# The last feed-forward's gate and up products computed by seven products of quarter blocks

## What was changed

Twenty of the 22 hidden tiles are taken in ten pairs, for gate and for up: 20 pairs. A pair is a 2 x 2 block matrix (two tiles, two halves of the 1024 input features), and the tokens are a 2 x 2 block matrix as well (two halves of the features, 256 early and 256 late tokens). Strassen's form in Winograd's variant makes the four result blocks from seven products of quarter blocks. Four sums of weight blocks are made for each pair, S1 and S3 on VectorE and S2 and S4 on GpSimd; A11, A12 and A22 are used as they are. Four sums of token blocks are made once. The sums of the results are made partly by accumulating in PSUM on a bank that has been copied out, partly by VectorE. The hidden tiles are kept for eight tiles at a time, and the down product is cut into three parts of 8, 8 and 6 tiles, each added to X; the products run in the order part a, down a, part b, down b, part c, down c. Tiles 0 and 1 stay as before. The weights are stored in another order in memory, and some semaphores are merged.

```diff
+def _products():
+    order = [("A11", 0), ("A12", 0)]
+    for p in range(NPAIRS):
+        order += [("S1", p), ("S2", p), ("S4", p)]
+        order += [("A11", p + 1)] * (p + 1 < NPAIRS) + [("S3", p)]
+        order += [("A12", p + 1)] * (p + 1 < NPAIRS) + [("A22", p)]
+    return order
...
+PARTS = ((0, 22), (22, 50), (50, 70))
+PART_TILES = ((0, 8), (8, 16), (16, 22))
...
+        BANK_A, BANK_B, BANK_C = (0, 5), 1, (4, 7)
...
+        def moving(kind):
+            return {"A11": (XH[:, 0:4, EARLY], XL[:, 0:4, EARLY]), "A12": (XH[:, 4:8, EARLY], XL[:, 4:8, EARLY]),
+                    "S4": (XH[:, 4:8, LATE], XL[:, 4:8, LATE]), "S1": (TH[:, 0], TL[:, 0]), "S2": (TH[:, 1], TL[:, 1]),
+                    "S3": (TH[:, 2], TL[:, 2]), "A22": (TH[:, 3], TL[:, 3])}[kind]
+        def product_bank(kind, p):
+            return BANK_B if kind == "A12" else (BANK_C if kind in ("S1", "S4") else BANK_A)[p % 2]
...
+            def sums_of(p):
+                w = SRAW[p % 2]
+                a11, a12 = w[:, 0, 0:S], w[:, 0, S:2 * S]
+                pool.wait_ge(sem(f"sraw{p % 2}0"), 16 * (p // 2 + 1))
+                if p:
+                    pool.wait_ge(*low_made("S2", p - 1))
+                pool.wait_ge(sem("s_dve"), 2 * p + 1)
+                pool.tensor_tensor(SB[:, 1, :], SB[:, 0, :], a11, ALU.subtract).then_inc(sem("s_made"), 1)
+                if p:
+                    pool.wait_ge(*low_made("S4", p - 1))
+                pool.wait_ge(sem("s_made"), 2 * p + 1)
+                pool.tensor_tensor(SB[:, 2, :], a12, SB[:, 1, :], ALU.subtract).then_inc(sem("s_made"), 1)
+            def token_sums():
+                pool.wait_ge(sem("normed"), NDB[6] + 4)
+                pool.tensor_tensor(T1[:], YA[:, :, LATE], YA[:, :, EARLY], ALU.subtract).then_inc(sem("pool_tokens"), 1)
+                pool.wait_ge(sem("high_tokens"), 1)
+                pool.tensor_tensor(TL[:, 0], T1[:], TH[:, 0].bitcast(F32), ALU.subtract).then_inc(sem("pool_tokens"), 1)
+                pool.wait_ge(sem("split_lo"), SPLIT_TB[7])
+                pool.tensor_tensor(T4, YC[:, :, EARLY], YC[:, :, LATE], ALU.subtract).then_inc(sem("pool_tokens"), 1)
+                pool.wait_ge(sem("pool_tokens"), 3)
+                pool.tensor_tensor(T4, T4, T1[:], ALU.add).then_inc(sem("pool_tokens"), 1)
...
+            def ffn_by_pairs(k):
+                unrooted(k, (0, 1))
+                all_released()
+                behind(k, FIRST["up3"] + 2, (2, 3))
+                def product(s):
+                    kind, p = PRODUCTS[s]
+                    v, h = divmod(s, 2)
+                    pe.wait_ge(*low_made(kind, p))
+                    if kind == "A11" and p == 0:
+                        pe.wait_ge(sem("unrooted_copied"), 5)
...
+                    elif kind == "S2":
+                        pe.wait_ge(sem("p1_copied"), p + 1)
+                    elif kind == "S4":
+                        pe.wait_ge(sem("p5_copied"), p + 1)
+                    elif kind == "S3":
+                        pe.wait_ge(sem("u_copied"), p + 1)
+                    elif kind == "A22":
+                        pe.wait_ge(sem("c22_made"), p + 1)
+                    if p == 0 and kind in ("S1", "S2", "S3", "A22"):
+                        pe.wait_ge(*{"S1": (sem("pool_tokens"), 2), "S2": (sem("dve_tokens"), 2), "S3": (sem("dve_tokens"), 4),
+                                     "A22": (sem("dve_tokens"), 5)}[kind])
+                    w = v_chunk(2, v) % 3
+                    hi, lo = half_of(HI[w], h), half_of(LO[w], h)
+                    xh, xl = moving(kind)
+                    bank = PS[:, product_bank(kind, p), EARLY]
+                    opens = kind in ("A11", "A12", "S1")
+                    for t in range(4):
+                        a, z = hi[:, t * P:(t + 1) * P], lo[:, t * P:(t + 1) * P]
+                        mm(bank, a, xh[:, t, :], start=opens and t == 0, stop=False, skip_group_check=True)
+                        mm(bank, a, xl[:, t, :], start=False, stop=False, skip_group_check=True)
+                        ins = mm(bank, z, xh[:, t, :], start=False, stop=t == 3, skip_group_check=True)
+                    ins.then_inc(sem("chunk_used" if h else "half_done"), 1)
+                def down_blocks(part, m, blocks):
+                    t0, t1 = PART_TILES[part]
+                    w = chunk(FIRST[f"d{PART_NAMES[part]}3"] + m, 0, 0)
+                    ins = split_product(PS[:, 2 + m % 2, :], w, blocks, blocks, (HH, HL), first=blocks[0] == 0,
+                                        last=blocks[-1] == t1 - t0 - 1)
+                    if blocks[-1] == t1 - t0 - 1:
+                        used(ins)
...
+                for part in range(2):
+                    for s in range(2 * PARTS[part][0], 2 * PARTS[part][1]):
+                        product(s)
+                    pe.wait_ge(sem("hid_lo"), 2 * FT + PART_TILES[part][1] - 1)
+                    down_free(part, 0)
+                    down_blocks(part, 0, range(7))
+                    pe.wait_ge(sem("hid_lo"), 2 * FT + PART_TILES[part][1])
+                    down_blocks(part, 0, range(7, 8))
+                    for m in range(1, DT):
+                        down_free(part, m)
+                        down_blocks(part, m, range(8))
...
-            ffn(2, 6)
+            ffn_by_pairs(6)
...
+            def after_product(s):
+                kind, p = PRODUCTS[s]
+                bank = PS[:, product_bank(kind, p), EARLY]
+                if kind == "A11":
+                    act.wait_ge(*product_done(kind, p))
+                    if p:
+                        act.wait_ge(sem("c11_made"), p)
+                    A(P1C, bank, ACT.Copy).then_inc(sem("p1_copied"), 1)
+                elif kind == "S1":
+                    act.wait_ge(*product_done(kind, p))
+                    if p:
+                        act.wait_ge(sem("c22_made"), p)
+                    A(P5C, bank, ACT.Copy).then_inc(sem("p5_copied"), 1)
+                elif kind == "S2":
+                    act.wait_ge(*product_done(kind, p))
+                    if p:
+                        act.wait_ge(sem("c12_made"), p)
+                    A(UC, bank, ACT.Copy).then_inc(sem("u_copied"), 1)
...
+            def forms_lo(n_v, halves=(0, 1)):
+                n = v_chunk(2, n_v)
+                if TOGETHER[n_v] and 0 in halves:
+                    v.wait_ge(sem("hi_ready"), n + 1)
+                    V.tensor_tensor(LO[n % 3][:], both_forms(n_v), HI[n % 3][:].bitcast(F32), ALU.subtract)\
+                        .then_inc(sem("lo_ready"), 1)
+                elif not TOGETHER[n_v]:
+                    for h in halves:
+                        kind, p = PRODUCTS[2 * n_v + h]
+                        v.wait_ge(*high_made(kind, p))
+                        V.tensor_tensor(half_of(LO[n % 3], h), form(kind, p), half_of(HI[n % 3], h).bitcast(F32),
+                                        ALU.subtract).then_inc(sem("lo_ready" if h else "lo_half"), 1)
...
+            def first_sum(p):
+                if p:
+                    v.wait_ge(*low_made("S1", p - 1))
+                v.wait_ge(sem(f"sraw{p % 2}1"), 16 * (p // 2 + 1))
+                V.tensor_tensor(SB[:, 0, :], SRAW[p % 2][:, 1, 0:S], SRAW[p % 2][:, 1, S:2 * S], ALU.add)\
+                    .then_inc(sem("s_dve"), 1)
+            def third_sum(p):
+                if p:
+                    v.wait_ge(*low_made("S3", p - 1))
+                v.wait_ge(sem(f"sraw{p % 2}0"), 16 * (p // 2 + 1))
+                v.wait_ge(sem(f"sraw{p % 2}1"), 16 * (p // 2 + 1))
+                V.tensor_tensor(SB[:, 3, :], SRAW[p % 2][:, 0, 0:S], SRAW[p % 2][:, 1, 0:S], ALU.subtract)\
+                    .then_inc(sem("s_dve"), 1)
...
+            def second_tokens():
+                link(V.tensor_tensor(DSHIFT, MOD[:, 6 * DT + 4:6 * DT + 8], MOD[:, 6 * DT:6 * DT + 4], ALU.subtract))
+                v.wait_ge(sem("pool_tokens"), 1)
+                for t in range(4):
+                    c = 6 * DT + 4 + t
+                    ins = V.scalar_tensor_tensor(out=T2[:, t, :], in0=YC[:, t, LATE], scalar=MOD[:, c:c + 1],
+                                                 in1=T1[:, t, :], op0=ALU.add, op1=ALU.subtract)
+                ins.then_inc(sem("dve_tokens"), 1)
+            def third_tokens():
+                v.wait_ge(sem("pool_tokens"), 3)
+                for t in range(4):
+                    ins = V.scalar_tensor_tensor(out=T3[:, t, :], in0=YC[:, t, LATE], scalar=DSHIFT[:, t:t + 1],
+                                                 in1=YA[:, t, LATE], op0=ALU.add, op1=ALU.subtract)
+                ins.then_inc(sem("dve_tokens"), 1)
...
+            def after_product(s):
+                kind, p = PRODUCTS[s]
+                bank = PS[:, product_bank(kind, p), EARLY]
+                dst = H if p % 2 else G
+                if kind == "A12":
+                    v.wait_ge(*product_done(kind, p))
+                    v.wait_ge(sem("p1_copied"), p + 1)
```

(139 more changed lines are left out.)

261 lines of the change are left out of this document (231 added, 30 removed).

## What the kernel has to compute

```python
def modulate(x, g, shift, scale):
    return rms_norm(x, g) * (1 + scale[:, None, :]) + shift[:, None, :]

def swiglu(h, w1, w3, w2):
    return (jax.nn.silu(h @ w1) * (h @ w3)) @ w2

def second_block(x, c, ..., ffn2_w1, ffn2_w3, ffn2_w2):
    ...
        x = x + mod[:, 1, 2][:, None, :] * y
        h = modulate(x, norm_g[l, 2], mod[:, 2, 0], mod[:, 2, 1])
        x = x + 0.5 * mod[:, 2, 2][:, None, :] * swiglu(h, ffn2_w1[l], ffn2_w3[l], ffn2_w2[l])
    return x
```

## Where the time went without the edit

| what | value |
|---|---|
| time, median of three runs | 1868.12 us (1867.55 to 1869.95) |
| span of the profiled execution | 1863.9 us |
| TensorE busy | 1855.8 us (100%), 8,814 products |
| weight loads busy | 1488.2 us (80%) |
| VectorE busy | 1071.2 us (57%) |
| ScalarE busy | 742.6 us (40%) |
| GpSimd busy | 60.0 us (3%) |
| DMA | 111 GB/s over the span |

### Profiler output for the unedited kernel

One profiled execution on the slowest core, in us unless ns is written; L12 is line 12 of the kernel. 1 busy time (PEld: TensorE's weight loads), 2 busy tenths in 40 slices (PEclk: granted clock), 3 DMA queues, 4 the chain that ended last, 5 costly groups with the idle time before them and its releaser, 6 DMA issues.

```text
span 1863.9 us, 24687 instructions
## 1 busy us (share of the span) xinstructions
PE 1855.8 (100%) x8814; PEld 1488.2 (80%) x8816; DVE 1071.2 (57%) x1755; ACT 742.6 (40%) x1251; POOL 60.0 (3%) x104
## 2 busy tenths in 40 slices
PE   9999999999999999999999999999999999999999
PEld 7777778888888888888888888767768888888887
DVE  7777456757666566733334457867785773333332
ACT  6465445442223233432323334456555452232221
POOL 0001000001111000000000010100000000000000
PEclk9999999999999999999999999999999999999999
DMA  5212213447777563333232332211112333333332
GB/s 187 90 57 68 66 59 121 135 140 227 233 217 226 186 207 111 91 98 101 90 101 91 113 102 91 81 57 54 50 57 68 102 91 102 91 100 97 96 112 90
DMA packets 58285, 207.71 MB, mean 111 GB/s; under 512 B 6688, under 2 KB 6816, under 8 KB 58208
## 3 DMA queue, kind: packets, MB, share of 16 engines
q1 hardware_dynamic: 47232, 167.67, 28.6%
q0 software_dynamic: 10976, 39.00, 6.7%
HBM read 204.48 MB, written 2.10 MB: 111 GB/s over the span
## 4 chain that ended last, share of the span: by engine, by line
PE 97%; DVE 2%; issue 1%; ACT 0%; DVEq 0%; ACTq 0%
PE PS L499 27%; PE PS L501 27%; PE PS L500 27%; PE PS L996 2%; PE PS L1036 2%; PE PS L1023 1%; PE PS L607 1%; PE PS L608 1%; PE PS L611 1%; PE PS L535 1%; PE PS L652 1%; PE PS L539 1%; PE PS L536 1%; PE PS L943 1%; PE PS L768 1%
## 5 line engine op out<-in xcount | busy, mean ns | idle before, releaser
L1693 DVE TENSOR_TENSOR LO<-RAW,HI 128x1024 fp32r<-128x1024 f32 x309 | 377.9, 1223 | 396.3 <-ACT HI L1204 394.4
L499 PE MATMUL PS<-XH,HI 128*128 128x512 f32 x1424 | 561.9, 395 | 0.0
L501 PE MATMUL PS<-XH,LO 128*128 128x512 f32 x1424 | 554.9, 390 | 0.0
L500 PE MATMUL PS<-XL,HI 128*128 128x512 f32 x1424 | 554.4, 389 | 0.0
L1204 ACT ACTIVATE HI<-RAW 128x1024 fp32r<-128x1024 f32 x309 | 326.6, 1058 | 521.7 <-PE PS L501 507.1
L499 PEld LDWEIGHTS PS<-XH,HI 128*128 128x128 f32 x1424 | 267.3, 188 | 61.6 <-issue 7.8
L501 PEld LDWEIGHTS PS<-XH,LO 128*128 128x128 f32 x1424 | 267.3, 188 | 56.9
L500 PEld LDWEIGHTS PS<-XL,HI 128*128 128x128 f32 x1424 | 267.5, 188 | 53.4
L499 PE MATMUL PS<-HIDH,HI 128*128 128x512 f32 x528 | 205.4, 389 | 0.0
L500 PE MATMUL PS<-HIDL,HI 128*128 128x512 f32 x528 | 205.4, 389 | 0.0
L501 PE MATMUL PS<-HIDH,LO 128*128 128x512 f32 x528 | 205.4, 389 | 0.0
(11 more groups left out here) (408 smaller groups left out, 2123.9 us busy)
## 6 DMA issues: line engine op xcount, KB each, us to landing
RAW<-weights SPq DMA_DIRECT2D x309, 512.0 KB, 3.5
ADA<-ada POOLq DMA_DIRECT2D x72, 512.0 KB, 4.6
y_out<-X SPq DMA_DIRECT2D x8, 256.0 KB, 4.7
X<-x_in SPq DMA_DIRECT2D x3, 512.0 KB, 7.4
RAW<-weights SPq DMA_DIRECT2D x4, 256.0 KB, 5.2
X<-x_in SPq DMA_DIRECT2D x2, 256.0 KB, 4.0
COND<-condition POOLq DMA_DIRECT2D x1, 512.0 KB, 4.7
SQC<-squares SPq DMA_DIRECT2D x1, 320.0 KB, 8.5
```

The costliest lines, as they stand in the source:

```text
L499: mm(bank, a, moving[0][:, t, :], start=start, stop=False)
L500: mm(bank, a, moving[1][:, t, :], start=False, stop=False)
L501: ins = mm(bank, z, moving[0][:, t, :], start=False, stop=stop)
L1693: V.tensor_tensor(LO[n0 % 3][:], RAW[n0 % 3][:], HI[n0 % 3][:].bitcast(F32), ALU.subtract)\
```

## Forecast, written ahead of the run

The prediction took TensorE to bound the stage, busy 120.00 of 120.00 us. From 1868 us it took off 16 for the products and added 5 for waiting and changes: 1857 us, between 1843 and 1877.

## Timing with the edit

The edit cost 0.51% of the run time.

The changed kernel takes 1877.6 us (median of four runs, 1876.25 to 1879.89) against 1867.87 us: 1.0051 times the time before, with a 95% interval of 1.0037 to 1.0065. It is slower. The profiled execution took 1876.25 us, its span is 1874.6 us.

The account below looks back on a forecast made before the run.

Parts of the forecast that it names:

- The gain of the products: Gate and up blocks: 1,680 products of 256 columns at 0.120 us, 201.6 us in place of 217.6, 16 us saved.
- the load would be the limit: Gate and up products: loading 128 x 128 weights, not the columns, may set the pace; 128-column products come every 0.11 us.
- I estimate 4 us of waiting there: Before the first pair: token sums run through GpSimd, ScalarE and VectorE in turn while tiles still arrive; 4 us lost.
- The strongest way to slower: Twenty sets of seven: GpSimd's two sums hold VectorE up, losing 24 us, about 1881 us; chance of slower overall 0.25.
- nearly full but hidden: During the pairs' products: VectorE busy 8 to 9 us of each 10, hidden since splits run two blocks ahead.
- 1 us at the changes between products and down parts: Where products and down parts alternate: 1 us of cost estimated for the changes.

## Review

### Why the prediction was wrong

The change made the kernel 9.7 us slower; a gain of 11 us was forecast, with 1843 to 1877 us as the range. In the profiled executions the stretch from the out projection's last product to the end grew by 9.0 us (365.5 to 374.5). That is 16 us saved by the products, as forecast, 16.3 us lost at the start, where 4 were forecast, and 8.7 us lost elsewhere, where 1 was forecast.

- **The gain of the products was right.** Forecast were 1,680 products of 256 columns at 0.120 us, 201.6 us in place of 217.6. In the changed kernel they start 0.120 us apart. Products of 128 columns behind loads of 128 x 128 weights had come 0.11 us apart before, so the forecast feared that the load would be the limit; it was not. The Trainium skill, in "TensorE: Matmul & The Clock Gate", section "LDWEIGHTS (loading the stationary operand)", gives a load as its columns divided by 1.2 in ns, from which 107 ns is an estimate for 128 columns. The 0.11 us agrees.

- **The step that failed is the price of the start: "I estimate 4 us of waiting there".** It was worked out for the token sums alone, before the first pair. The start cost 16.3 us: with the token sums left out and the first pair's weight sums made later, the same kernel took 1860.46 us (0.9964 times before, 0.995 to 0.9978), and the stretch from the out projection's last product to the end fell from 374.5 to 358.2 us; before the change it is 365.5. That is the main cause: with these two pieces gone the change is a gain, though that kernel leaves out sums that the product needs. Of the 16.3 us, 9.5 are waits of TensorE (14.3 us in the changed kernel, 4.8 with both pieces gone). The other 6.8 are left for the clock, of which 0.87 and 0.97 were granted in the two early stretches, and 1.00 with both pieces gone. The pieces:

  - *The token sums*, 9.4 us, of which 2.9 lie before the first pair, where the forecast looked, and 6.5 behind it: without them alone the stretch is 365.1 us and the kernel takes 1867.5 us. In the first 44 products VectorE is busy 72.90 of 76.17 us. TensorE waits once for low parts of the sums for 3.6 us, for a weight split behind them in VectorE's queue for 1.3 us, and for the last low part of the norm's result, held by GpSimd, for 2.0 us. GpSimd's four operations (2.4 to 2.9 us each) do not run beside VectorE's: VectorE's operations that read two SBUF tiles stood until GpSimd's ended, 5.82 us for four that took 1.67 us in the run in which GpSimd had nothing to do there. Moved to VectorE, the same operations end the hold and lengthen the queue: 1.8 us less in all, not clear of the spread, with one wait of 5.9 us.

  - *The first pair's weight sums*, which the prediction had not priced at all: they stand in VectorE's queue between the last weight split and the square sums that the norm needs. VectorE's two cost about 1.2 us there, and GpSimd's two then stretched the square sums from 0.76 to 2.89 us. TensorE stood 2.95 us, and the granted clock fell to half for the products behind it (0.43 us apart for 0.227). With these sums made 5 us later, behind the second tile of the norm, where VectorE has time to spare, the stretch to the first pair fell from 33.1 to 27.5 us and the kernel took 1873.77 us, all else as changed. Of those 5.6 us 3.4 stay saved at the end: TensorE comes earlier to the part where it waits for the token sums, and the clock of that part fell to 0.93 from 0.97. That the two kinds of work hurt here is shown by moving them; the split between VectorE's own 1.2 us and GpSimd's hold is read from the trace.

- **The strongest way to slower named the right mechanism and the wrong place.** It had GpSimd's sums hold VectorE up in each of the twenty sets, 24 us in all. The hold is there: splits of 512 columns took 1.01 to 1.05 us on average with GpSimd's sums beside them and 0.69 without. It costs next to nothing there: the 56 products of the second part take 82.8 us with S2 and S4 on GpSimd and with all of them on VectorE, and TensorE waits for no split there. Moving all of GpSimd's later sums to VectorE, with the starts out of the way, was worth 1.2 us (358.2 to 357.0 us to the end), which the spread of the runs does not tell from nothing. The hold costs where VectorE's next result is the one TensorE stands for: before the norm and at the first pair. That this way's 1881 us lies near the measured time is chance.

- **The second step that failed is VectorE "nearly full but hidden".** In the second part VectorE is busy 77.30 of 83.05 us, 9.3 us of each ten where 8 to 9 were forecast (the forecast's own terms add to 6.9 to 8.6). The forecast put its waits at nothing; the part takes 2.2 us over the 80.6 us of products at full speed, and such waits make most of the 8.7 us lost outside the start. "1 us at the changes between products and down parts" was near: at the first two down parts TensorE waited 0.2 us each for the last hidden tile (HL).

- **What is left of the gain.** No kernel here that makes every sum is faster than the one before: the best, with the first pair's weight sums later and with the token operations and GpSimd's later sums on VectorE, took 1869.31 us, 0.9999 times before (0.999 to 1.0009). Of the 16 us that the products give, 8.5 arrive when both starts are gone and GpSimd's later sums are on VectorE too (357.0 against 365.5 us). The rest goes in the three parts, 3.7, 2.2 and 1.4 us over full speed in that run. Most of it is one wait: the product on A22 needs VectorE's sum of the product two before it (S3), and where VectorE has a split of 1.2 us in front of that sum, TensorE waits 0.23 us in every second pair (0.46 until its products follow each other in 0.120 us again). Twice in the first part, where the hidden tiles 0 and 1 are finished as well, it waits longer, 1.1 and 1.3 us, or 1.7 and 2.2 with GpSimd's later sums. Spreading those was not tried, so that they are the reason for the longer waits is not shown.

### What to carry to other kernels

A transform that takes products off a full TensorE pays in the steady state and costs at its start: price the first pass by the queues of the engines that prepare it, operation by operation, in the stretch where TensorE has no other work, and not as a share of the steady load. GpSimd is no second VectorE for sums of two SBUF tiles: while one of them runs, the other's next such operation stands, so such work belongs where VectorE is ahead of its reader, or on VectorE itself. An operation that is merely early is not free: put into an in-order queue ahead of what TensorE waits for, it costs its time, and it can cost a slower clock after the wait.

### What the runs showed of the hardware

- The hold goes by operands. During one GpSimd sum of 2.85 us, VectorE's operation with one input in PSUM took its usual 0.75 us, and the next, with two SBUF inputs, 2.05 us in place of 0.75.
- A wait of TensorE can be paid twice. After the 2.95 us wait the granted clock went from 2.4 to 1.2 GHz, and products of 512 columns lay 0.43 us apart; the stretch to the first pair had a mean clock of 0.87. With a wait of 0.7 us in its place it stayed at 1.00.
- The same wait does not always end the same way: near 750 us a wait of 1.21 us is in the trace of both kernels, in a part that the change leaves alone, and the clock fell after it in one trace and not in the other, which is about 1.6 us. A wait of 2.18 to 2.20 us for the same sum stands in the first part of five traces; the clock fell after it in two (0.61 over the next 4.4 us, with the weight sums later) and stayed at 1.00 in three. Of 34 timed executions of the kernel before, nine with spans of 1864.1 to 1864.9 us have a mean clock of 1.000, and sixteen with spans of 1867.2 to 1868.1 have 0.998.
- Products of 256 columns with a fresh 128 x 128 weight block each start 0.120 us apart, 0.007 us more than half of the 0.227 us of 512 columns. Products of 128 columns behind such loads came 0.11 us apart, so the load alone did not set the 0.120 us.
